# First pass of a conformer trunk: later parameters, scale and shift on ScalarE, three weight units in fp32

**Trace summary.** One profiled execution on the slowest core, in us unless ns is written; L12 is line 12 of the kernel. 1 busy time (PEld: TensorE's weight loads), 2 busy tenths in 40 slices (PEclk: granted clock), 3 DMA queues, 4 the chain that ended last, 5 costly groups with the idle time before them and its releaser, 6 DMA issues.

```text
span 2075.1 us, 22230 instructions
## 1 busy us (share of the span) xinstructions
PE 1994.2 (96%) x8640; PEld 1626.6 (78%) x8640; DVE 1065.5 (51%) x1163; ACT 673.2 (32%) x720; POOL 333.4 (16%) x173
## 2 busy tenths in 40 slices
PE   6889999979998999999999999999999999999996
PEld 2668888748787888888888888888888888888885
DVE  5968988976897857223323323322322332333244
ACT  4334445544333241331232132123123213212332
POOL 3648999940000000000000000000000000000001
PEclk9999999979999999999999999999999999999998
DMA  9963433223885458222222222222222222222212
GB/s 398 393 249 142 152 140 133 109 114 137 349 326 214 180 194 304 99 101 101 81 101 101 101 82 100 101 101 85 98 100 101 101 85 97 101 101 82 100 62 81
DMA packets 46082, 300.71 MB, mean 145 GB/s; under 512 B 4704, under 2 KB 4704, under 8 KB 10976
## 3 DMA queue, kind: packets, MB, share of 16 engines
q1 hardware_dynamic: 46048, 300.29, 38.6%
HBM read 296.08 MB, written 4.19 MB: 145 GB/s over the span
## 4 chain that ended last, share of the span: by engine, by line
PE 76%; DVE 9%; POOL 7%; issue 4%; ACT 2%; DMA 2%; SPq 0%; DVEq 0%; POOLq 0%; ACTq 0%
PE ps L388 49%; PE ps L393 24%; POOL wlo L1216 3%; DVE adar L895 2%; POOL pacc L1255 2%; DVE raw L895 2%; DVE wlo L912 1%; PE ps L490 1%; POOL adar L1259 1%; DVE ps L972 1%; DMA adar<-ada 1%; DVE hlo L901 1%; ACT whi L590 1%; DMA pr<-par 1%; POOL s L1223 0%
## 5 line engine op out<-in xcount | busy, mean ns | idle before, releaser
L388 PE MATMUL ps<-hhi,whi 128*128 128x512 f32 (+1 forms) x1792 | 659.2, 395 | 24.7 <-ACT hhi L611 6.9
L388 PE MATMUL ps<-hlo,whi 128*128 128x512 f32 (+1 forms) x1792 | 657.8, 394 | 10.2 <-DVE hlo L901 10.2
L590 ACT ACTIVATE whi<-raw 128x2048 fp32r<-128x2048 f32 x176 | 336.2, 1910 | 640.1 <-PE ps L393 640.1
L393 PE MATMUL ps<-hhi,wlo 128*128 128x512 f32 (+1 forms) x1792 | 436.2, 390 | 0.0
L388 PEld LDWEIGHTS ps<-hhi,whi 128*128 128x128 f32 x1792 | 341.4, 191 | 98.5 <-issue 23.3
L912 DVE TENSOR_TENSOR wlo<-raw,whi 128x2048 fp32r<-128x2048 f32 x151 | 346.0, 2292 | 127.9 <-ACT whi L590 127.9
L388 PEld LDWEIGHTS ps<-hlo,whi 128*128 128x128 f32 x1792 | 340.3, 190 | 85.2 <-issue 9.4
L388 PE MATMUL ps<-dhi,whi 128*128 128x512 f32 x1024 | 397.5, 389 | 0.0
L388 PE MATMUL ps<-dlo,whi 128*128 128x512 f32 x1024 | 397.4, 389 | 0.0
L393 PEld LDWEIGHTS ps<-hhi,wlo 128*128 128x128 f32 x1792 | 337.3, 188 | 70.2
L1151 DVE SCALAR_TENSOR_TENSOR xb<-ps,modb,xb 128x512 f32<-128x512 f32 x128 | 90.2, 747 | 374.5 <-PE ps L393 365.2
(11 more groups left out here) (118 smaller groups left out, 847.7 us busy)
## 6 DMA issues: line engine op xcount, KB each, us to landing
raw<-w SPq DMA_DIRECT2D x176, 1024.0 KB, 4.8
adar<-ada SPq DMA_DIRECT2D x48, 1024.0 KB, 6.2
raw<-ada SPq DMA_DIRECT2D x48, 1024.0 KB, 7.1
xb<-xT SPq DMA_DIRECT2D x8, 1024.0 KB, 9.1
out<-xb SPq DMA_DIRECT2D x5, 512.0 KB, 4.3
out<-xb SPq DMA_DIRECT2D x6, 256.0 KB, 3.7
csb<-c SPq DMA_DIRECT2D x1, 1024.0 KB, 4.9
quad<-c SPq DMA_DIRECT2D x1, 1024.0 KB, 7.0
```

What stands on the lines that cost most here:

```text
L388: return pe.matmul(ps[:, bank, :], whi[:, slot, tile * P:(tile + 1) * P], x, start=first, stop=False, skip_group_check=True)
L393: return pe.matmul(ps[:, bank, :], wlo[:, slot, tile * P:(tile + 1) * P], x, start=False, stop=last, skip_group_check=True)
L590: act.activation(whi[:, q % WS, :], raw_slot(q), ACT.Copy).then_inc(whi_done, 1)
```

**Starting point.**

- median of the runs: 2075.66 us (2075.43 to 2080.9)
- the profiled execution, time and span: 2077.07 us, 2075.1 us
- TensorE busy over the span: 96%
- VectorE busy, 40 to 53.5 us, 53.5 to 67 us: 13.50 of 13.50 us in each
- TensorE busy, 53.5 to 67 us: 11.36 of 13.50 us
- bytes moved, 40 to 53.5 us, 53.5 to 67 us: 422 GB/s, 389 GB/s
- granted TensorE clock, 24 to 32, 32 to 40, 40 to 53.5 us: 0.95, 0.50, 0.95
- VectorE, one ada unit, one scaling or rest of h, one split, in the chain of waits: 2.21, 0.60, 2.20 us
- ends of VectorE's last split of the pass and of unit 6 on TensorE: 130.5, 132.4 us

**Task.**

```python
cs = jax.nn.silu(c)
mod = cs @ ada_w[i] + ada_b[i]
sh1, sc1, g1, sh2, sc2, g2 = [m[:, None, :] for m in jnp.split(mod, 6, axis=-1)]
h = rms_norm(x, norm1_g[i]) * (1 + sc1) + sh1
y = conformer_conv(h, conv_w_in[u], conv_b_in[u], ...)   # begins with h @ w_in + b_in
x = x + g1 * y
h = rms_norm(x, norm2_g[i]) * (1 + sc2) + sh2
x = x + g2 * sq_relu_mlp(h, mlp_w1[i], mlp_w2[i])
return rms_norm(x, final_g)
```

**Change tried.** The parameters are used by VectorE after two ada units, and their product with the gain is formed there once. c is loaded behind the first quarter of x. ScalarE, not GpSimd, forms scale and shift of each group. Units 0, 2 and 4 are multiplied from `raw` and from the unsplit h (`h32`) in fp32; they are not split, so that the counts of splits are now taken by `parts(q)`. The slot of such a unit, and the buffers of its two groups of h, are free when TensorE has used them. TensorE does ten products of the identity at the start.

```diff
+NATIVE = (0, 2, 4)
...
+        def parts(q):
+            return q + 1 - sum(n <= q for n in NATIVE)
...
             def load_unit0(q):
-                if q >= 2:
-                    sp.wait_ge(wlo_done, q - 1)
+                if q - 2 in NATIVE:
+                    sp.wait_ge(unit_done, q - 1)
+                elif q >= 2:
+                    sp.wait_ge(wlo_done, parts(q - 2))
                 sp.dma_start(raw[:, q % 2:q % 2 + 1, :], w[:, q:q + 1, :]).then_inc(w0_in[q % 2], 16)
...
+            load_x(0)
             sp.dma_start(csb[:], c.partition_broadcast(P)).then_inc(c_in, 16)
+            load_x(1)
             load_ada0(0)
-            load_x(0)
-            load_x(1)
-            load_ada0(1)
             load_x(2)
             load_x(3)
+            load_ada0(1)
             sp.dma_start(pr[:], par).then_inc(par_in, 16)
             load_ada0(2)
             load_unit0(0)
...
+            def native_unit(q):
+                wait_raw(pe, q)
+                for kk in range(2):
+                    k = 2 * q + kk
+                    pe.wait_ge(hf_ready, k + 1)
+                    for o in range(8):
+                        t = slice((8 * kk + o) * P, (8 * kk + o + 1) * P)
+                        last = pe.matmul(ps[:, o, :], raw[:, q % 2, t], h32[kk][:], start=k == 0, stop=False,
+                                         skip_group_check=True)
+                    last.then_inc(unit_done if kk else native_done, 1)
...
+            pe.wait_ge(ident_set, 1)
+            for _ in range(10):
+                pe.matmul(ps[:, 7, 0:P], ident[:], ident[:], start=True, stop=True, skip_group_check=True)
...
-            outer_units(A0, 0)
+            for q in range(A0, A1 - 1):
+                if q in NATIVE:
+                    native_unit(q)
+                else:
+                    first_unit(q)
+            last_unit(A0, 0, range(8))
...
-            act.wait_ge(c_in, 16)
-            act.activation(csb[:], csb[:], ACT.Silu).then_inc(cs_ready, 1)
-            preload(ACT.Sqrt)
             for k in range(KC):
+                if k == 4:
+                    act.wait_ge(c_in, 16)
+                    act.activation(csb[:], csb[:], ACT.Silu).then_inc(cs_ready, 1)
+                    preload(ACT.Sqrt)
                 act.wait_ge(x_in[k // 4], 16)
...
+            def scale_shift(k):
+                if k == 0:
+                    act.wait_ge(small, 3)
+                act.wait_ge(ada_used, 2 * k + 2)
+                act.activation(modb[:, 2 * k:2 * k + 1], mod[:, 2 * k:2 * k + 1], ACT.Identity,
+                               scale=col("norm1_g", k), bias=b1p[:, k:k + 1]).then_inc(small, 1)
+                act.activation(modb[:, 2 * k + 1:2 * k + 2], mod[:, 2 * k + 1:2 * k + 2], ACT.Identity,
+                               bias=col("ada_b", 2 * k + 1)).then_inc(small, 1)
...
                 if k >= 2:
                     act.wait_ge(hlo_done, k - 1)
+                    if (k - 2) // 2 in NATIVE:
+                        before = NATIVE.index((k - 2) // 2)
+                        act.wait_ge(unit_done if k % 2 else native_done, NATIVE[before] + 1 if k % 2 else before + 1)
...
             for k in range(1, KC):
-                if k % 2:
+                if k % 2 and (k + 1) // 2 not in NATIVE:
                     split_hi((k + 1) // 2)
+                scale_shift(k)
                 h_first(k)
...
-            dve.wait_ge(par_in, 16)
-            dve.tensor_scalar(b1p[:, 0:KC], ...).then_inc(small, 1)
...
-            for a in range(3):
-                ada_reduce(a)
+            ada_reduce(0)
+            ada_reduce(1)
+            dve.wait_ge(par_in, 16)
+            dve.tensor_scalar(b1p[:, 0:KC], ...).then_inc(small, 1)
+            dve.tensor_scalar(b1p[:, KC:2 * KC], ...).then_inc(small, 1)
+            dve.wait_ge(small, 2)
+            dve.tensor_tensor(b1p[:, 0:KC], b1p[:, 0:KC], col("norm1_g", 0, KC), ALU.mult).then_inc(small, 1)
+            ada_reduce(2)
...
-            split_lo(0)
...
-                if k % 2:
+                if k % 2 and (k + 1) // 2 not in NATIVE:
                     split_lo((k + 1) // 2)
...
-            pool.wait_ge(small, 2)
-            for k in range(KC):
...
```

More of the change, by code:

```diff
@@ L49 @@
 FIN_POOL = 11
-SMALL_G1 = 2 * KC + 4
+SMALL_G1 = 2 * KC + 5
 PARAMS = [("ada_b", ADA), ("norm1_g", KC), ("norm2_g", KC), ("final_g", KC), ("b_in", 2 * KC), ("b_dw", KC),
@@ L143, in trunk_kernel @@
         small = sem("small")
-        mod_sum = sem("mod_sum")
+        native_done = sem("native_done")
         row_done = sem("row_done")
@@ L238, in load_unit @@
             def load_unit(q, off=0):
-                sp.wait_ge(wlo_done, q - RAW + 1 + off)
+                sp.wait_ge(wlo_done, parts(q - RAW) + off)
                 sp.dma_start(raw[:, q % RAW:q % RAW + 1, :], w[:, bass.ds(q + off, 1), :]
@@ L305, in load_ada_b @@
                 if a % 4 >= 2 and a < ADA_B + 4:
-                    sp.wait_ge(wlo_done, B0 - 3 + a % 4)
+                    sp.wait_ge(wlo_done, parts(B0 - 4 + a % 4))
                 else:
@@ L358, in _ @@
                 else:
-                    sp.wait_ge(wlo_done, W2_0 + m + 3)
+                    sp.wait_ge(wlo_done, parts(W2_0 + m + 2))
                     sp.dma_start(raw[:, m % 2:m % 2 + 1, :], w[:, W2_0 + m + 4:W2_0 + m + 5, :]
@@ L398, in outer_unit @@
                 i, first = (0, s == 0) if i is None else (i, False)
-                pe.wait_ge(whi_done, 2 * i + (q + s + 1))
+                pe.wait_ge(whi_done, 2 * i + parts(q + s))
                 for kk in range(2):
@@ L408, in outer_unit @@
                     if kk == 0:
-                        pe.wait_ge(wlo_done, 2 * i + (q + s + 1))
+                        pe.wait_ge(wlo_done, 2 * i + parts(q + s))
                     for o in range(8):
@@ L412, in outer_unit, with first_unit @@
                 last.then_inc(unit_done, 1)
+            def first_unit(q):
+                s = q % 2
+                pe.wait_ge(whi_done, parts(q))
+                for kk in range(2):
+                    k = 2 * q + kk
+                    pe.wait_ge(hhi_done, k + 1)
+                    for o in range(8):
+                        high(o, s, 8 * kk + o, ch(hhi, k), False)
+                    pe.wait_ge(hlo_done, k + 1)
+                    for o in range(8):
+                        high(o, s, 8 * kk + o, ch(hlo, k), False)
+                    if kk == 0:
+                        pe.wait_ge(wlo_done, parts(q))
+                    for o in range(8):
+                        last = low(o, s, 8 * kk + o, ch(hhi, k), False)
+                last.then_inc(unit_done, 1)
+            def native_unit(q):
+                wait_raw(pe, q)
+                for kk in range(2):
+                    k = 2 * q + kk
+                    pe.wait_ge(hf_ready, k + 1)
+                    for o in range(8):
+                        t = slice((8 * kk + o) * P, (8 * kk + o + 1) * P)
+                        last = pe.matmul(ps[:, o, :], raw[:, q % 2, t], h32[kk][:], start=k == 0, stop=False,
+                                         skip_group_check=True)
+                    last.then_inc(unit_done if kk else native_done, 1)
             def outer_units(q, h0, order=range(8)):
@@ L420, in outer_units, with last_unit @@
                 outer_unit(q, 0, h0, 3)
-                pe.wait_ge(wlo_done, q + 8)
+                last_unit(q, h0, order)
+            def last_unit(q, h0, order):
+                pe.wait_ge(wlo_done, parts(q + 7))
                 pe.wait_ge(hlo_done, h0 + KC)
@@ L431, in inner_unit @@
             def inner_unit(slot, bank, q, off=0):
-                pe.wait_ge(whi_done, off + (q + 1))
+                pe.wait_ge(whi_done, off + parts(q))
                 for k in range(KC):
@@ L436, in inner_unit @@
                     high(bank, slot, k, ch(hlo, k), False)
-                pe.wait_ge(wlo_done, off + (q + 1))
+                pe.wait_ge(wlo_done, off + parts(q))
                 for k in range(KC):
@@ L549, in w2_rest @@
                         w2_unit(s, W2_0 + s, 16 * b + 2 * i)
-            pe.wait_ge(whi_done, W2_0 + 1)
+            pe.wait_ge(whi_done, parts(W2_0))
             pe.wait_ge(relu_done, 2)
@@ L558, in _ @@
                 if n == 0:
-                    pe.wait_ge(wlo_done, W2_0 + 1)
+                    pe.wait_ge(wlo_done, parts(W2_0))
                 for nn in range(2):
@@ L622, in _ @@
             act.activation(ta[0:1, :], ps[0:1, 6, :], ACT.Copy).then_inc(row_copied, 1)
-            split_hi(0)
             root(1, 7)
             preload(ACT.Sigmoid)
+            def scale_shift(k):
[6 more added lines that the diff above has]
+                               bias=col("ada_b", 2 * k + 1)).then_inc(small, 1)
             def h_first(k):
-                act.wait_ge(small, 2 * k + 4)
+                act.wait_ge(small, 2 * k + 5)
                 act.wait_ge(scaled_done, k + 1)
@@ L635, in h_first @@
                 h_hi(k, k, h32[k % 2])
```

(32 more changed lines are left out.)

**Outcome.** New time over old: 1.0083, so slower.

The kernel with the change took 2094.93 us in the median of 4 runs (2091.86 to 2098.05), the kernel before 2078.2 us in the median of the 4 runs beside them (2075.43 to 2080.9; the table above has the median of three of these). The ratio is 1.0083, with a 95% interval of 1.0071 to 1.0095: slower by about 17 us. The profiled execution of the kernel after took 2096.17 us, its span 2094.2 us, against 2075.1 us before, 19.1 us more.

A forecast was written before the change was run, and what follows sets the result against it. VectorE was taken to pace the first pass before the change; after it, waiting loads cancel the early gain, and +1 at the start and +7.4 for units 2 and 4 end the pass about 8 us later: 2083 us, range 2074 to 2088.

The forecast's parts named there:

- the start of unit 0: First fp32 unit on TensorE in the first pass: begins near 33 us at the low clock, ends near 49.
- the end of the split unit in each ring: First pass, TensorE finishing a split unit behind VectorE's work, before the next fp32 unit: 3.9 us per two units.
- the tail of the pass: Last stretch of the first pass, for which the forecast added no time.
- VectorE sets the pace of the first pass before the change: First pass, 32 to 130 us: VectorE busy without a gap, 13.46 us for two of the 16 row groups.
- the head: Start of the first pass: VectorE works during the parameter wait, first scaling near 32 us instead of 35.68, gain about 4.
- A fp32 unit takes 13.7 us, a split one 10.9: TensorE, 16 products per unit: about 0.86 us per fp32 product, against 3 x 0.23 for three fp32r products.
- The load of unit 2 waits for TensorE: Load queue, first pass: issue only near 49 us (before 41.79), ada unit 10 behind it, at VectorE near 56.4.
- A ring of 30.6 us for two units, twice: First pass, units 2 and 4: 13.7 fp32 unit, 7.4 loads, 5.6 VectorE, 3.9 split unit's end; against 26.9, +7.4 in all.
- The pass ends about 8 us later: End of the first pass: +1 at the start and +7.4 for units 2 and 4; what follows hangs on it.
- The way to the other side: First pass: loads land so early VectorE never waits; 4 us and part of the splits' 4.4 stay, about 2068 us.

**Why the direction was right and the size too small.**

The forecast was 2083 us, with the first pass ending about 8 us later; measured were 2094.93 us, 17 us more than the kernel before, with the pass ending 18.45 us later in the trace. The mechanism was the forecast one, but three of its terms were too small: the start of unit 0 (by 2.6 us), the end of the split unit in each ring (by 4.1 us together) and the tail of the pass (by 2.8 us). The main cause of the measured outcome, 17 us more, is the order of the loads together with the new wait: the load of unit 2 (and 4, and 6) now waits until TensorE has finished the fp32 unit whose slot it takes, and the ada units that VectorE needs next stand behind it in the one load queue. With only these three loads moved two ada units further back, the kernel took 2078.3 us against 2078.64 before (ratio 1.000, 0.999 to 1.001): the loss was gone, with all fp32 products in place. With only the wait, and every weight unit split as before, the kernel took 2090.13 us, 1.0059 times the time before. The rest of the loss comes with the fp32 units, for which the load queue waits longer (40.5 us against 29.6 with the wait alone); no run separates that part further.

Point by point:

- *VectorE sets the pace of the first pass before the change, and the head brings about 4 us.* The first scaling came at 32.27 us, as said (near 32). But alone the head brought nothing: with everything of the change but the fp32 units the kernel took 2078.8 us against 2078.64. About 2 of the 4 us were the split of unit 0, which belongs to the fp32 units. Of the rest 0.8 us came, as VectorE had to wait for the variance of x until 30.24 us (31.00 before), and it did not show in the time.
- *A fp32 unit takes 13.7 us, a split one 10.9.* The chain of waits has 13.75 us for the fp32 unit at the full clock, with two instructions for each product. Right.
- *The load of unit 2 waits for TensorE, ada unit 10 behind it, and the head's gain is gone.* Right, and with the order of the loads it is the cause. The load was issued at 51.59 us, where 49 was said, and VectorE had the ada unit at 59.23, where 56.4 was said. Of the error of 2.6 us 2.2 are in the start of unit 0: the first scaling was in time, but ScalarE, which forms h from it, was busy from 32.26 us with a table load of 1.28 us, a small operation, and the two operations for scale and shift, so that h began at 34.25 and TensorE at 35.21, not 33. The unit itself took 16.37 us, against 16 in the forecast; the granted clock from 32 to 40 us was 0.57.
- *A ring of 30.6 us for two units, twice:* an fp32 unit on TensorE, the loads released by its end, VectorE's work on them, the end of the next split unit. The ring was there. It took 33.8 us (51.59 to 85.35) and 32.2 us (85.35 to 117.56). Loads (7.6 and 7.35), VectorE (5.8) and the fp32 unit (13.75) came out near their forecast of 7.4, 5.6 and 13.7. The step that failed is the end of the split unit, which was taken at 3.9 us from a TensorE that had not stopped, and measured 6.6 and 5.3, together 4.1 us too little. The kernel before had shown both: 16 such products took 3.9 us there (from 122.81), but 5.3 us when TensorE came to them after a wait of 2.15 us (from 82.50). The windows of the kernel after show the clock behind it (start:end us, window, busy time and count of TensorE's products, its weight loads, VectorE, ScalarE, GpSimd, then the granted clock, DMA share, GB/s):

```profile
59.00:65.00 6.00, 0.30 (x2) 0.00 (x1) 5.77 (x7) 1.44 (x2) 0.00 (x0) 0.91 1.00 423
65.00:71.50 6.50, 6.50 (x17) 5.11 (x18) 5.57 (x6) 0.00 (x0) 0.00 (x0) 0.56 1.01 426
71.50:85.30 13.80, 13.80 (x34) 6.15 (x33) 13.50 (x13) 6.19 (x11) 0.00 (x0) 1.00 0.47 199
92.70:98.40 5.70, 0.00 (x0) 0.00 (x0) 5.70 (x7) 1.45 (x2) 0.00 (x0) 0.67 1.02 430
98.40:103.70 5.30, 5.23 (x17) 4.22 (x18) 5.30 (x7) 0.00 (x0) 0.00 (x0) 0.71 1.01 422
```

  TensorE stood nearly idle for the 6 us in which it waited for VectorE, and VectorE for the loads before that, and then worked with a granted clock of 0.56 (0.71 in the second ring), near the lower of its two levels, 1.2 GHz of 2.4. The idle time that the ring itself makes lowers the clock, and the lower clock makes the ring longer. The third window shows the other resource that was wasted: while TensorE did its fp32 unit and the load queue stood still, the loads moved 199 GB/s, and 426 in the window before.
- *The pass ends about 8 us later, and what follows hangs on its end.* The second half is right: ScalarE's split of unit 9, the first work behind the pass, came 18.45 us later and the span grew by 19.1 us. The first half falls short by the errors above: 2.8 us by the start of ada unit 10, 2.9 and 1.5 us in the two rings, together 7.2; and 2.8 us more behind ada unit 26, which was 15.6 us later than before (109.21 to 124.82). That last part lies in the tail, which the forecast took as unchanged: 2.2 us in two stretches in which TensorE, after a wait, began slowly (granted clock 0.85 and 0.76, before the change 1.00 and 0.83), and 0.6 us for scale and shift, now on ScalarE between them.
- *The way to the other side, loads so early that VectorE never waits, near 2068 us.* With the loads moved back VectorE hardly waited, and the time was that of before, not 2068. Two units then took 26.2 us instead of 26.9, so 0.7 us came of each 2.2 us split. TensorE's own work for two units is 24.7 us (13.75 and 10.9) and that of the loads about 24.5 us at 428 GB/s, an estimate; which of them held the pace is not shown. No run gave the fp32 units a slot of their own, with no load waiting for TensorE; what the change could then bring stays open.

**What to carry to other kernels.**

When a buffer's release moves from an early engine to a late one, look at what stands behind its load in the same queue: a wait for a free slot holds back every later transfer, also those whose slots are free. Put such a load behind the transfers that the pacing engine needs next, and work out the ring (release, load, use, next release) with each step's time at the clock that the idle time in the ring leaves. Work taken off one engine pays only so far as the others have room: here TensorE, which took the work, and the loads were within 2.5 us of VectorE's 26.9 us for two units.

**What was not expected of the hardware.**

The same 16 fp32r products took 3.9 us when TensorE came to them nearly without a stop and 6.6 and 5.3 us after 5.7 and 5.85 us without work. The length of the wait alone does not settle it: in the kernel before, eight such products took 2.11 us after a wait of 2.09 us (at 55.51) and 3.62 us after one of 2.15 us (at 82.50). And with the loads at 422 to 430 GB/s in the windows above, the second of two transfers of 1 MB, issued 0.4 us after the first when nothing had been issued for over 11 us, was used 7.24, 6.95 and 6.87 us after its issue, in three cases almost alike.
